# Experts' outputs summed per token by gate-matrix products on TensorE, and two weight refills cut in quarters

### Which function is being tuned?

```python
g_val, g_idx = lax.top_k(p_group, 1)                 # one of 4 groups
e_val, e_loc = lax.top_k(p_exp, EXPERT_TOPK)         # two of its 8 experts
gates = g_val * e_val / jnp.sum(e_val, axis=-1, keepdims=True)
...
hdn = jax.nn.silu(xb @ w_gate[e]) * (xb @ w_up[e])   # 1024 -> 512
return hdn @ w_down[e]                               # 512 -> 1024
...
jnp.zeros_like(x2).at[tok_rows].add(yr * g_rows[:, None])
...
x = layer_norm(ALPHA * x + moe(x))                   # before the next layer
```

### Which lines change?

The scatter to `y_rows` and the reload are gone from the usual path. For each pair VectorE builds a matrix with a row per gathered slot and a column per token, holding the gate where the slot is that token's and zero elsewhere; TensorE multiplies it with the pair's outputs in SBUF and keeps the sum over 16 pairs in five PSUM banks. The other work has three banks left: hidden products and hidden transposes share bank 2, outputs use bank 6, and gathered rows go through bank 0 in two halves. The order on TensorE is altered: the first expert's output comes after the second's gate and up products. Gate and up weights of experts 3 and 4 are loaded in four quarters, each released as soon as a quarter of the products of expert 0 or 1 is done. The LayerNorm's rows are spread during experts 20 to 23, and the convolution's weights are all issued around the last two experts.

```diff
+    SUM_BANKS = {0: (3, 5), 1: (7, 1)}
+    SMALL_SUM = bank[4][:, 0:D // 4]
+    PARTS, IN_PARTS = 4, (3, 4)
...
# SyncE
+            if e in IN_PARTS:
+                for part in range(PARTS):
+                    if part < PARTS - 1:
+                        sp.wait_ge(gu_part, (PARTS - 1) * (len(IN_PARTS) * layer + e - 3) + part + 1)
+                    else:
+                        sp.wait_ge(gu_psum, NE * layer + e - 2)
+                    cs = slice(PC * part, PC * (part + 1))
+                    sp.dma_start(WG[k][:, cs, :], ...).then_inc(ld_wg[k], 16)
+                    sp.dma_start(WU[k][:, cs, :], ...).then_inc(ld_wu[k], 16)
+                return
...
-        load_conv(0, (0, 1))
-        load_outputs(0)
-        load_conv(0, (2,))
-        load_conv(1)
+        load_conv(0)
+        sp.wait_ge(gu_psum, NE - 1)
+        load_conv(1, (0, 1))
+        sp.wait_ge(dn_psum, NE - 1)
+        load_conv(1, (2,))
...
-        load_outputs(1)
...
# GpSimd
             for q in range(NPAIR):
                 gather(q)
-                if q >= LAG:
-                    scatter(q - LAG)
-            for q in range(NPAIR - LAG, NPAIR):
-                scatter(q)
...
# VectorE
+        def token_sums(layer, q):
+            Q = NPAIR * layer + q
+            dve.wait_ge(ix_used, Q + 1)
+            wait(dve, cmb_psum, sums(layer, q - 2, 2))
+            for i, (lo, n) in enumerate(TILES):
+                last = V_.tensor_scalar(OHT[q % 2][:, lo:lo + n], IOTA_PAIR[:, 0:n], TOKS[:, q, i:i + 1], SLOTG[:, q:q + 1],
+                                        ALU.is_equal, ALU.mult)
+            last.then_inc(oht_ready, 1)
...
             for j, i in enumerate(STEPS):
-                for k in range(2):
-                    dve.wait_ge(ld_y[2 * j + k], 16 * (layer + 1))
-                    V_.scalar_tensor_tensor(x, YG[0:n, 2 * j + k, :], GATE[0:n, 2 * i + k:2 * i + k + 1], x,
-                                            ALU.mult, ALU.add).then_inc(y_used, 1)
+                dve.wait_ge(cmb_psum, sums(layer, NPAIR - 1, j))
...
+                    last = V_.tensor_tensor(x, x, y, ALU.add)
...
# TensorE
+            def add_tile(q, i):
+                y, (lo, n) = YP[:, q % NYP, :], TILES[i]
+                first, final = q == 0, q == NPAIR - 1
+                if n == 128:
+                    for half, b in enumerate(SUM_BANKS[i]):
+                        last = mm(bank[b][:, :], OHT[q % 2][:, lo:lo + n], y[:, 512 * half:512 * half + 512], start=first, stop=final)
+                else:
+                    for r in range(4):
+                        last = mm(SMALL_SUM[NS * r:NS * r + NS, :], OHT[q % 2][:, lo:lo + n], y[:, D // 4 * r:D // 4 * (r + 1)],
+                                  start=first, stop=final)
+                last.then_inc(cmb_psum, 1)
+            def add_pair(q, tiles):
+                pe.wait_ge(oht_ready, NPAIR * layer + q + 1)
+                pe.wait_ge(y_evac, base + 2 * q + 2)
+                for i in tiles:
+                    add_tile(q, i)
...
+            def step(e):
+                E, k, s, v = base + e, e % 2, slot_of(layer, e), e // 2 % 2
+                pe.wait_ge(xg_evac, 2 * (base // 2 + e // 2 + 1))
+                wait(pe, ht_evac, E if e > 1 else base)
+                pe.wait_ge(ld_wg[s], gate_up_loads(layer, e // 6, e % 6))
+                gate_up(XGT[v][:, :, CAP * k:CAP * k + CAP], WG[s], WU[s], gate_up_bank(e),
+                        (ld_wu[s], gate_up_loads(layer, e // 6, e % 6)), gu_part if e + 3 in IN_PARTS else None).then_inc(gu_psum, 1)
                 if e % 2 == 0 and e // 2 + 2 < NPAIR:
                     find_rows(e // 2 + 2)
+                if e == 1:
+                    hidden_turned(0)
                 if e % 2 == 1 and e // 2 + 1 < NPAIR:
+                    gathered(e // 2 + 1, 0)
+                if e > 0:
+                    output(e - 1)
+                if e % 2 == 1 and e // 2 + 1 < NPAIR:
+                    gathered(e // 2 + 1, 1)
+                if e > 0:
+                    hidden_turned(e)
+                if e >= 2 and e % 2 == 0:
+                    add_pair(e // 2 - 1, STEPS[0:2])
+                if e >= 3 and e % 2 == 1:
+                    add_pair(e // 2 - 1, STEPS[2:3])
+                if e in LN_STEPS:
+                    norm_row(LN_STEPS.index(e))
```

More of the change, by code:

```diff
@@ L149, in build_in @@
     SLOTI, SLOTQ, TOKI, IDXC, FLAG = common(6), common(6), common(2, 3, 2), common(2), common(2)
-    TOKF, IDXG, IDXY, HITS = common(3, 2), common(NE // 2), common(NE // 2), common(NE // 2)
+    TOKF, IDXG, HITS, SLOTG, TOKS = common(3, 4), common(NE // 2), common(NE // 2), common(NE // 2), common(NE // 2, 3)
+    GA, GB = common(1), common(1)
     ZERO = common(2 * SLOTS // 128)
@@ L153, in build_in @@
     TOP8, GIX, EIX, GSUM, RR, DEN = common(8), common(8), common(8), common(3), common(3), common(3)
-    HOT, HOTK, LG, PEN, RANKT = common(3, NE), common(6, NE), common(NG + NE), common(NG), common(2, NE)
+    HOTS = common(9 * NE)
+    HOT, HOTK = HOTS[:, 0:3 * NE].rearrange("p (i e) -> p i e", i=3), HOTS[:, 3 * NE:9 * NE].rearrange("p (i e) -> p i e", i=6)
+    LG, PEN, RANKT = common(NG + NE), common(NG), common(2, NE)
     STATS, MV, VE, RSTD = common(12), common(3, 2), common(3), common(3)
@@ L200, in build_in @@
     XROW = moe(2, D)
+    OHT = [moe(NTOK), HOTS]
+    JUNK = HID.rearrange("p k f -> p (k f)")
     XG = XROW[:, 0, :]
@@ L238, in build_in @@
     dve_own = sem("dve_own")
-    rb_zero, rb_set, tab_psum, tab_sb = (sem(n) for n in ("rb_zero", "rb_set", "tab_psum", "tab_sb"))
+    rb_set, tab_psum, tab_sb = (sem(n) for n in ("rb_set", "tab_psum", "tab_sb"))
     xT_psum, xT_evac, proj_psum, proj_evac = (sem(n) for n in ("xT_psum", "xT_evac", "proj_psum", "proj_evac"))
@@ L258, in build_in @@
     ld_wd = [sem(f"ld_wd{k}") for k in range(3)]
+    gu_part = sem("gu_part")
     oh_slot, oh_half, oh_ready, ix_psum, ix_ready, xg_T, xg_evac, gu_psum, silu_done, h_done, ht_T, ht_evac, dn_psum, y_evac = (
@@ L261, in build_in @@
     xr_ld = [sem(f"xr_ld{k}") for k in range(2)]
-    st_y = [sem(f"st_y{k}") for k in range(NYP)]
-    ld_y = [sem(f"ld_y{j}") for j in range(6)]
+    ix_used, oht_ready, cmb_psum = sem("ix_used"), sem("oht_ready"), sem("cmb_psum")
     x_alpha, y_used, pe_passed, pool_passed = sem("x_alpha"), sem("y_used"), sem("pe_passed"), sem("pool_passed")
@@ L267, in build_in @@
         sem("cv_" + n) for n in ("in_T", "in", "psum", "h", "u", "z", "lT", "lsb"))
-    more = [{n: sem(f"more{i}_{n}") for n in ("scat", "w", "tok", "gath", "T", "Tevac", "gu", "silu", "h", "hT", "hTe", "dn", "y", "st")} for i in range(DEPTH)]
+    more = [{n: sem(f"more{i}_{n}") for n in ("scat", "w", "tok", "gath", "T", "Tevac", "gu", "silu", "h", "hT", "hTe", "dn", "y", "st", "zero", "yl")} for i in range(DEPTH)]
     def linker(eng, own):
@@ L301, in slot_loads, with gate_up_loads, gate_up_bank, sums @@
         return 16 * (before + 2 * i + u // 3 + 1)
-    def store_count(layer, q):
-        return 16 * (layer * (NPAIR // NYP) + q // NYP + 1)
+    def gate_up_loads(layer, i, u):
+        loads = [(l, e) for l in range(layer + 1) for e in range(NE if l < layer else 6 * i + u + 1)
+                 if slot_of(l, e) == slot_of(layer, u)]
+        return 16 * sum(PARTS if e in IN_PARTS else 1 for l, e in loads)
+    SUM_BANKS = {0: (3, 5), 1: (7, 1)}
+    SMALL_SUM = bank[4][:, 0:D // 4]
+    def gate_up_bank(e):
+        return bank[3 if e == 1 else 2]
+    def sums(layer, pair, j):
+        return 3 * (NPAIR * layer + pair) + j + 1
+    LN_STEPS = (20, 21, 22, 23)
     NPAIR = NE // 2
+    PARTS, IN_PARTS = 4, (3, 4)
+    PC = DC // PARTS
     def row_loads(layer, q):
@@ L403, in load_gate_up @@
             k = slot_of(layer, u)
+            if e in IN_PARTS:
[5 more added lines that the diff above has]
+                    cs = slice(PC * part, PC * (part + 1))
+                    sp.dma_start(WG[k][:, cs, :], t["w_exp_gate"][layer, e].rearrange("(p c) f -> p c f", c=DC)[:, cs, :]).then_inc(ld_wg[k], 16)
+                    sp.dma_start(WU[k][:, cs, :], t["w_exp_up"][layer, e].rearrange("(p c) f -> p c f", c=DC)[:, cs, :]).then_inc(ld_wu[k], 16)
+                return
             if e >= 3:
@@ L442, in experts @@
                 sp.wait_ge(s["st"], 16 * n_more)
+                for j in range(6):
+                    i = STEPS[j // 2]
+                    lo, n = TILES[i]
+                    sp.dma_start(YG[0:n, j, :], token_rows(yrows_d[layer], j % 2, lo, n)).then_inc(s["yl"], 16)
+                sp.wait_ge(s["yl"], 96)
             with sp.Else():
                 sp.nop()
[L446 to L452, removed]
         sp.wait_ge(smp_O, 4)
@@ L471, in _ @@
         sp.wait_ge(dn_psum, NE - 2)
-        load_conv(0, (0, 1))
-        load_outputs(0)
-        load_conv(0, (2,))
-        load_conv(1)
+        load_conv(0)
[3 more added lines that the diff above has]
+        load_conv(1, (2,))
+        sp.wait_ge(dn_psum, NE)
```

(200 more changed lines are left out.)

7 lines of the change are left out of this document (4 added, 3 removed).

### What does the profiler show before the change?

How to read it: one execution, slowest core, us unless ns; L and a number is a source line. 1 busy time by engine, 2 the same in 40 slices (tenths; PEclk the granted TensorE clock), 3 DMA queues, 4 the chain that set the end, 5 groups by cost and what they waited for, 6 DMA issues and landing times.

```text
span 1483.3 us, 14991 instructions
## 1 busy us (share of the span) xinstructions
PE 1316.1 (89%) x5832; PEld 591.3 (40%) x5832; DVE 328.7 (22%) x1087; ACT 259.6 (18%) x569; POOL 120.2 (8%) x167
## 2 busy tenths in 40 slices
PE   9999999989998898898885998889989899899882
PEld 6656544533333333332223775533323333233220
DVE  0154225531111111111004222532111111111004
ACT  1123340021111111111113000112111111111113
POOL 3101020101000100000001000100100000000001
PEclk9999899899999999999997999889998999999996
DMA  9840634949999999999998444359999999999983
GB/s 220 215 171 21 175 106 156 400 183 422 418 422 421 419 422 419 422 419 418 422 365 298 159 171 172 125 209 387 421 417 423 420 420 421 419 421 421 419 332 99
DMA packets 94941, 474.30 MB, mean 320 GB/s; under 512 B 16147, under 2 KB 21827, under 8 KB 78484
## 3 DMA queue, kind: packets, MB, share of 16 engines
q1 hardware_dynamic: 82700, 456.65, 76.6%
q0 software_dynamic: 11104, 13.80, 3.6%
q10 hardware_dynamic: 1064, 2.86, 0.6%
HBM read 474.85 MB, written 22.52 MB: 335 GB/s over the span
## 4 chain that ended last, share of the span: by engine, by line
PE 40%; DMA 37%; SPq 8%; issue 7%; DVE 4%; POOL 2%; ACT 1%; ACTq 0%; POOLq 0%; DVEq 0%
DMA mem<-w_exp_up 35%; PE bank L1595 9%; PE bank L1592 7%; SPq L406 7%; PE bank L1717 6%; PE bank L1473 4%; PE bank L1607 4%; PE bank L1271 2%; ACT mem L648 1%; PE bank L1436 1%; PE bank L1299 1%; DVE mem L1221 1%; DMA mem<-y_rows 1%; PE bank L1543 1%; DMA mem<-w_attn_in 1%
## 5 line engine op out<-in xcount | busy, mean ns | idle before, releaser
L1595 PE MATMUL bank<-mem 128*64 128x512 f32 x1024 | 496.5, 642 | 86.0 <-DMA mem<-w_exp_up 86.0
L1592 PE MATMUL bank<-mem 128*64 128x512 f32 x1024 | 506.1, 644 | 2.9 <-ACT mem L648 2.9
L1595 PEld LDWEIGHTS bank<-mem 128*64 128x64 f32 x1024 | 145.1, 147 | 347.0 <-issue 217.2
L648 ACT COPY mem<-bank 64x512 f32<-64x512 f32 (+7 forms) x351 | 169.5, 503 | 566.9 <-PE bank L1607 194.5
L1607 PE MATMUL bank<-mem 128*64 128x512 f32 x1024 | 242.0, 605 | 2.1 <-DVE mem L1193 2.1
L1188 DVE TENSOR_TENSOR mem<-mem,bank 64x512 f32<-64x512 f32 x64 | 44.3, 692 | 608.7 <-ACT mem L651 608.7
L1592 PEld LDWEIGHTS bank<-mem 128*64 128x64 f32 x1024 | 141.4, 147 | 73.6 <-issue 65.2
L651 ACT ACTIVATE mem<-bank 64x512 f32<-64x512 f32 x64 | 37.7, 589 | 586.5 <-PE bank L1595 586.5
L1271 PE MATMUL bank<-mem 128*128 128x128 f32 (+4 forms) x790 | 114.2, 273 | 21.0 <-DVE mem L961 4.0
L1271 PEld LDWEIGHTS bank<-mem 128*128 128x128 f32 (+4 forms) x790 | 82.3, 158 | 119.2 <-issue 95.4
L1607 PEld LDWEIGHTS bank<-mem 128*64 128x64 f32 x1024 | 70.6, 138 | 122.2 <-issue 115.8
(11 more groups left out here) (189 smaller groups left out, 664.6 us busy)
## 6 DMA issues: line engine op xcount, KB each, us to landing
mem<-w_exp_gate SPq DMA_DIRECT2D x64, 2048.0 KB, 32.6
mem<-w_exp_up SPq DMA_DIRECT2D x64, 2048.0 KB, 31.3
mem<-w_exp_down SPq DMA_DIRECT2D x64, 2048.0 KB, 35.3
mem<-w_conv_in SPq DMA_DIRECT2D x6, 2048.0 KB, 19.1
mem<-w_attn_in SPq DMA_DIRECT2D x5, 2048.0 KB, 16.1
mem<-w_attn_out SPq DMA_DIRECT2D x1, 4096.0 KB, 16.3
mem<-cache_k_a SPq DMA_DIRECT2D x16, 256.0 KB, 2.6
mem<-y_rows SPq DMA_DIRECT2D x8, 512.0 KB, 6.3
```

Of the source, the lines that this page charges most:

```text
L648: return nc.scalar.copy(out, in_)
L1592: mm(out[0:CAP, :], x[:, c, :], wg[:, c, :], start=c == 0, stop=c == DC - 1)
L1595: last = mm(out[CAP:2 * CAP, :], x[:, c, :], wu[:, c, :], start=c == 0, stop=c == DC - 1)
```

### What were the times without the change?

| what | us |
|---|---|
| median of 3 runs (lowest, highest) | 1483.11 (1478.77, 1485.48) |
| profiled execution, its own time | 1484.94 |
| its span in the trace | 1483.3 |
| TensorE products busy | 1316.1 (89%) |
| VectorE busy | 328.7 (22%) |
| ScalarE busy | 259.6 (18%) |
| GpSimd busy | 120.2 (8%) |
| last of the down products ends | 1454.19 |

### What was predicted before the run?

Weight transfers at 420 GB/s were taken to bound the expert stages. Savings of 5.6, 6.5 and about 9 us made 21 us per layer, 42 us for two, less 2 us for index work: 1443 us, range 1430 to 1460.

### What happened to the run time?

New time over old: 0.9855, so faster.

The changed kernel takes 1461.68 us (median of 4 runs, 1460.31 to 1464.08) against 1483.48 us: ratio 0.9855, 95% interval 0.9834 to 0.9875. It is faster by about 22 us, where the forecast terms added up to 42 us and the time was put at 1443 us.

A forecast was written before the change was run, and what follows sets the result against it.

The forecast's parts named there:

- The price of a product: TensorE, per pair of experts: 0.435 us per 128x512 product, 2.0 us for the added products, perhaps 0.8 us of waiting.
- Stays below 15.0 us and is hidden: Expert stages: TensorE's 13.5 us per expert with the new products stays under the 15.0 us transfer of an expert's weights.
- No writing of output rows: Expert stages: 576 rows of 4 KB no longer written, 2.36 MB, saving 5.6 us per layer.
- earlier refills: Expert stages: refills start about 5 us earlier and gaps shrink by 1 to 2 us, saving 6.5 us per layer.
- The tail: After the last down product: copies, scatter, reload and sums of 17.8 us become 7.6 us, saving about 9 us per layer.
- The way to the other side: Expert stages: single-PSUM-bank handovers expose 2.5 us more per expert, TensorE becomes bound, kernel ends near 1523 us; slower 0.04.

### Why was the prediction wrong, and what in it was right?

The main cause: in the changed kernel TensorE, and no longer the weights' transfer, bounds the expert stages. The matrix products that sum the experts' outputs per token cost it 5.4 us per pair of experts, with their wait, and not the 2.8 us that were counted. With two of the four long sum products left out of the fourteen middle pairs of each layer, which leaves 3.7 us per pair, the kernel took 1436.2 us instead of 1461.7. With one more product in each of those pairs it took 1485.8 us, 24.1 us more, which is 28 times the 0.86 us of one product. So 25 us of gain lay behind the new work.

- **The price of a product, mis-sized by two.** The prediction read sixteen 128x512 products in 6.96 us and took 0.435 us for each. The sixteen counted there are instructions, and a float32 product is two of them: the code has eight products in that stretch. One costs 0.86 us behind another, as the run with an added product shows, and two (four instructions) take 1.91 or 1.96 us in the chain after. Per pair that is 3.9 us instead of 1.7 us for the four long products. The short ones take 0.6 us instead of 0.3, and the wait for the second output's copies 0.97 us instead of 0.8. The Trainium skill, page "FP8 and Floating Point Precision", section "TensorE Precision Notes", says that true FP32 takes four passes through the array. If a pass takes one cycle per column, four passes of 512 columns at 2.4 GHz are an estimated 853 ns by it, and the 0.86 us measured at a granted clock of 1.00 agree.

- **"Stays below 15.0 us and is hidden": the wrong comparison.** The prediction set TensorE's time per expert against the transfer of an expert's weights. TensorE needs 14.76 us per expert after (29.52 us per pair), still below the 15.0 us of an expert's weights. Yet it bounds the stage, since it works through all 32 experts while only 29 are refilled in the stage: three were loaded ahead. What must be compared is the whole stage: 468.8 us by TensorE, against the 456 us to which the stages fell when half the long sum products were left out and TensorE waited for up weights again. In layer 1 the last up weights land 439.3 us after the first gate product in the changed kernel and 440.5 us in that run; what differs is the work that TensorE still has then, 29.5 us against 15.6 us. Divided by 32, the two stages give 14.65 us per expert as it ran and an estimated limit of 14.25 us for work that stays hidden. Even with the right price the prediction's test would have called the work hidden.

- **No writing of output rows, and earlier refills: real, but behind the new bound.** The prediction gave them 12 us per layer. Counted from the first gate product of layer 1, the last up weights land 439.3 us later in the changed kernel and 456.5 us later before (landing at 1412.0 and 1437.35 us), so the transfers gained 17 us. Loading the gate and up weights of experts 3 and 4 in quarters makes 5 us of it: with whole refills put back into the changed kernel these weights land 4.8 us later, and with the quarters alone in the kernel before, where transfers are the bound, the stages fell by 5 us each and the time to 1478.6 us. What made the other 12 us, in which the removed writes were forecast at 5.6 us, was not taken apart. The stage could not use the gain: with whole refills the changed kernel took 1461.7 us, the same, with stages of 468.8 us.

- **The tail: right in layer 1, short in layer 0.** The tail is the time from the last expert's output to the end, or in layer 0 to the convolution's first product. The forecast was 9 us less per layer. Layer 1's tail fell by 8.3 us, 29.1 to 20.8. Layer 0's fell by 5.7 us. There the chain after goes through the load of the convolution's taps (`conv_w`, 5.4 us in flight from 784.99 us). TensorE then transposes the loaded rows and runs 5.5 us of filler products, whose results nobody reads and which stand behind that load in its order. Before, the reload of the outputs landed at 792.75 us and covered that load, which landed some 0.7 us ahead of it. No run moved it, so its cost of some 2 to 3 us is a reading of the chain only.

- **The way to the other side.** The prediction's strongest way to a slower kernel was that handovers through single PSUM banks cost 2.5 us per expert and make TensorE the bound. In the chain TensorE has one wait per pair, the 0.97 us counted above. TensorE did become the bound, but by the price of the products.

### What carries over to other kernels?

Count the cost of a matrix product by products, not by instructions in a trace: look in the code how many products there are in the stretch that the instructions cover. Before work is called hidden behind transfers, compare the whole stretch of the engine, for all its items, with the whole stretch of the transfers, which is shorter by what was loaded ahead. And when an engine becomes the bound, a saving elsewhere in that stage can be worth nothing until some of its work goes, as the earlier refills were here.

### What did the runs show of the hardware?

- Full queues are no proof that a stage waits for them. The changed kernel moves 420 GB/s in its stages at a queue share of 1.02, against 420 GB/s at 1.01 before, and its time grows by 24.1 us or falls by 25.5 us with TensorE's work alone. What tells is the chain of waits, where transfers are 2% and were 37% before. The Trainium skill, page "DMA: Bandwidth & Descriptors", section "Specifications", names 435 GB/s as the ceiling of the fabric and about 358 GB/s per core as half of what the memory gives two cores. With one core at work 420 GB/s were held here, below the first and above the second, so for this kernel the measurement decides.

- TensorE's clock was granted in full (1.00) from 1060 to 1160 us in the changed kernel, where the mean was 0.93 before. Before, TensorE paused for weights, and on returning ran for a while at the lower level, 1.2 GHz. In the kernel before it stood idle for most of the stretch from 1434 to 1438 us (busy for 1.2 us); then its granted clock was 0.50 from 1438 to 1440 us and 1.00 again from 1442 us. The up products' instructions (L1595) follow each other after 0.84 us there, and later after 0.42 us. Windows, and pieces of the chain:

```profile
1434.00:1436.00 2.00, 0.55 (x2) 0.00 (x0) 0.01 (x1) 0.36 (x1) 0.86 (x1) 1.00 0.69 276
1436.00:1438.00 2.00, 0.61 (x4) 0.32 (x6) 0.00 (x0) 0.00 (x0) 0.11 (x1) 0.99 0.59 227
1438.00:1440.00 2.00, 2.00 (x8) 0.51 (x6) 0.00 (x0) 0.00 (x0) 0.00 (x0) 0.50 0.51 203
...
1442.00:1444.00 2.00, 2.00 (x12) 0.71 (x10) 0.00 (x0) 0.00 (x0) 0.00 (x0) 1.00 0.31 125
```

```profile
1439.69 0.84 PE bank L1595
...
1441.89 0.42 PE bank L1595
```
